# Two chunks at a time in the core of a gated linear attention: another order of its small products

**Profile.** One profiled execution on the slowest core, in us unless ns is written; L12 is line 12 of the kernel. 1 busy time (PEld: TensorE's weight loads), 2 busy tenths in 40 slices (PEclk: granted clock), 3 DMA queues, 4 the chain that ended last, 5 costly groups with the idle time before them and its releaser, 6 DMA issues.

```text
span 1020.2 us, 14070 instructions; the slowest of 8 cores (1010.3 to 1020.2 us)
## 1 busy us (share of the span) xinstructions
PE 848.0 (83%) x5544; PEld 704.4 (69%) x5544; DVE 688.0 (67%) x1191; ACT 466.5 (46%) x820; POOL 112.2 (11%) x119
## 2 busy tenths in 40 slices
PE   5999999999999989889999999999999996610000
PEld 5877578999999889657668899999978763200000
DVE  4585457777777888765335777777778554187588
ACT  4464355555555657775545655555564534010000
POOL 1000000000000027200000000000000001047770
PEclk9999999999999999999899999999999996665555
DMA  9455034666666536272005665666653439549994
GB/s 281 121 184 171 15 106 133 181 187 186 188 186 186 177 86 185 82 207 62 1 1 174 194 188 185 186 190 182 187 195 109 126 100 317 211 144 339 334 336 170
DMA packets 48194, 173.22 MB, mean 170 GB/s; under 512 B 5520, under 2 KB 6672, under 8 KB 47744
## 3 DMA queue, kind: packets, MB, share of 16 engines
q1 hardware_dynamic: 36528, 129.85, 42.2%
q0 software_dynamic: 10800, 39.33, 11.5%
q10 hardware_dynamic: 800, 3.14, 1.0%
HBM read 171.12 MB, written 0.13 MB: 168 GB/s over the span
## 4 chain that ended last, share of the span: by engine, by line
PE 65%; DVE 17%; issue 7%; ACT 6%; DMA 3%; another core or an unknown queue 1%; SPq 0%; ACTq 0%; DVEq 0%
PE ps L605 11%; PE ps L592 10%; PE ps L593 10%; PE ps L594 10%; PE ps L629 9%; DVE ring_lo L572 3%; DMA ring<-stream 3%; DVE xn L2265 2%; DVE x L2279 2%; PE ps L1058 1%; PE ps L1287 1%; PE ps L922 1%; PE ps L1032 1%; PE ps L858 1%
## 5 line engine op out<-in xcount | busy, mean ns | idle before, releaser
L592 PE MATMUL ps<-ffn_x_hi,ffn_hi 128*128 128x256 f32 x704 | 198.4, 282 | 2.3 <-DVE ffn_x_lo L471 2.3
L593 PE MATMUL ps<-ffn_x_lo,ffn_hi 128*128 128x256 f32 x704 | 198.5, 282 | 0.0
L594 PE MATMUL ps<-ffn_x_hi,ring_lo 128*128 128x256 f32 x704 | 198.3, 282 | 0.0
L572 DVE TENSOR_TENSOR ring_lo<-ring,ffn_hi 128x1024 fp32r<-128x1024 f32 x132 | 157.5, 1221 | 0.0
L565 ACT ACTIVATE ffn_hi<-ring 128x1024 fp32r<-128x1024 f32 x132 | 138.6, 1053 | 38.8 <-PE ps L605 38.8
L592 PEld LDWEIGHTS ps<-ffn_x_hi,ffn_hi 128*128 128x128 f32 x704 | 133.2, 189 | 4.8 <-issue 3.0
L593 PEld LDWEIGHTS ps<-ffn_x_lo,ffn_hi 128*128 128x128 f32 x704 | 132.7, 188 | 1.8
L594 PEld LDWEIGHTS ps<-ffn_x_hi,ring_lo 128*128 128x128 f32 x704 | 133.1, 189 | 0.0
L1342 ACT ACTIVATE arena<-ps,prm 128x256 f32<-128x256 f32 x88 | 49.7, 565 | 137.0 <-PE ps L594 136.8
L572 DVE TENSOR_TENSOR ring_lo<-ring,early_hi 128x1024 fp32r<-128x1024 f32 x53 | 69.1, 1310 | 45.3 <-ACT early_hi L565 45.0
L1316 PE MATMUL ps<-x,cst 128*32 128x256 f32 x16 | 1.9, 634 | 115.8 <-DVE x L2279 115.8
(11 more groups left out here) (539 smaller groups left out, 1925.2 us busy)
## 6 DMA issues: line engine op xcount, KB each, us to landing
ring<-stream SPq DMA_DIRECT2D x241, 512.0 KB, 4.2
arena<-stream POOLq DMA_DIRECT2D x8, 512.0 KB, 7.7
prm<-params SPq DMA_DIRECT2D x1, 1124.0 KB, 12.6
cst<-consts SPq DMA_DIRECT2D x1, 1033.0 KB, 15.8
x<-x_in ACTq DMA_DIRECT2D x2, 512.0 KB, 5.3
arena<-keys ACTq DMA_DIRECT2D x1, 1024.0 KB, 8.6
early<-stream POOLq DMA_DIRECT2D x2, 512.0 KB, 16.6
arena<-arena SPq DMA_DIRECT2D x4, 128.0 KB, 4.1
```

Of the source, the lines that this page charges most:

```text
L572: nc.vector.tensor_tensor(ring_lo[:, n % RING, :], ring[:, n % RING, :], W_HI[name][tile % HI].bitcast(F32), ALU.subtract).then_inc(lo_ok, 1)
L592: nc.tensor.matmul(ps[:, bank, 0:width], w_hi[:, c, :], x_hi[:, c, :], start=(c == 0), stop=False)
L593: nc.tensor.matmul(ps[:, bank, 0:width], w_hi[:, c, :], x_lo[:, c, :], start=False, stop=False)
L594: last = nc.tensor.matmul(ps[:, bank, 0:width], w_lo[:, c, :], x_hi[:, c, :], start=False, stop=(c == KC - 1))
```

**Starting point.**

- median of 3 runs: 1020.95 us (1020.32 to 1021.82)
- profiled execution's own time: 1022.05 us
- its span, slowest core (core 1): 1020.2 us
- all cores' spans: 1010.3 to 1020.2 us
- busy over the span: PE, VectorE, ScalarE: 83%, 67%, 46%
- PE, 109 to 117 us / 120 to 126 us: busy 8.00 us of 8.00 / 6.00 of 6.00
- PE weight load, same stretches: busy 3.95 us / 1.89 us
- DMA share, 109 to 126 us: 0.00
- granted TensorE clock, 100 to 175 us: 1.00

**Task.**

```python
def step(state, inp):
    q_, k_, v_, g_ = inp
    b = jnp.cumsum(g_, axis=2)
    o_inter = jnp.einsum('bhtk,bhkv->bhtv', q_ * jnp.exp(b), state)
    ...
    att = jnp.einsum('bhtk,bhsk,bhtsk->bhts', q_, k_, decay)
    o_intra = jnp.einsum('bhts,bhsv->bhtv', att, v_)
    b_last = b[:, :, -1:, :]
    new_state = state * jnp.exp(b_last[:, :, 0, :, None]) + jnp.einsum(
        'bhsk,bhsv->bhkv', k_ * jnp.exp(b_last - b), v_)
    return new_state, o_inter + o_intra
```

**Change tried.** The products of chunks 0 and 1 are issued head by head, an even chunk's and an odd chunk's in turn: first the key-value products, then the local ones. Then come the third chunk's key-value products and the state products of chunk 1, then the local products of chunks 2 and 3 in turn, and last their state products in turn, behind a single wait for the last state. VectorE waits for `go_done` only ahead of the third update. The local product's start flag is now set once for each bank's first head.

```diff
-            for c in range(2):
-                for h in range(GH):
+            def chunk_local(c, h):
+
+                t, rows = c // 2, 64 * (c % 2)
+                return nc.tensor.matmul(chunk_out(c, h), attv[rows:rows + GC, h * TT + t, :], vv[rows:rows + GC, t, h * GDV:(h + 1) * GDV],
+                                        start=(h % 2 == 0), stop=(c == 0 and h % 2 == 1))
+
+            def chunk_state(c, h):
+
+                return nc.tensor.matmul(chunk_out(c, h), qbv[:, h, c * GC:(c + 1) * GC], stv[:, c % 2, h, :], start=False, stop=(h % 2 == 1))
+
+            for h in range(GH):
+                for c in range(2):
                     last = chunk_kv(c, h)
-                last.then_inc(kv_done, 1)
-            for c in range(NCH):
-                t, rows = c // 2, 64 * (c % 2)
-                if c == 2:
-                    pe.wait_ge(state_ok, 1)
-
-                    for h in range(GH):
-                        last = chunk_kv(c, h)
-                    last.then_inc(kv_done, 1)
-                if c:
-                    pe.wait_ge(state_ok, c)
-                for h in range(GH):
-                    last = nc.tensor.matmul(chunk_out(c, h), attv[rows:rows + GC, h * TT + t, :],
-                                            vv[rows:rows + GC, t, h * GDV:(h + 1) * GDV], start=True, stop=(c == 0))
-                    if c:
-                        last = nc.tensor.matmul(chunk_out(c, h), qbv[:, h, c * GC:(c + 1) * GC], stv[:, c % 2, h, :],
-                                                start=False, stop=True)
-                last.then_inc(go_done, 1)
+                    if h == GH - 1:
+                        last.then_inc(kv_done, 1)
+            for h in range(GH):
+                for c in range(2):
+                    last = chunk_local(c, h)
+                    if c == 0 and h == GH - 1:
+                        last.then_inc(go_done, 1)
+            pe.wait_ge(state_ok, 1)
+            for h in range(GH):
+                last = chunk_kv(2, h)
+            last.then_inc(kv_done, 1)
+            for h in range(GH):
+                last = chunk_state(1, h)
+            last.then_inc(go_done, 1)
+            for h in range(GH):
+                for c in range(2, 4):
+                    chunk_local(c, h)
+            pe.wait_ge(state_ok, 3)
+            for h in range(GH):
+                for c in range(2, 4):
+                    last = chunk_state(c, h)
+                    if h == GH - 1:
+                        last.then_inc(go_done, 1)
...
             for c in range(NCH - 1):
                 dve.wait_ge(kv_done, c + 1)
-                if c:
-                    dve.wait_ge(go_done, c)
+                if c == 2:
+                    dve.wait_ge(go_done, 2)
```

**Outcome.** The edit saved 0.7% of the run time.

| | before | after |
|---|---|---|
| median of 9 runs each | 1021.82 us | 1015.21 us |
| ratio, 95% interval | | 0.993 (0.991 to 0.9951) |
| profiled execution's own time | 1022.05 us | 1013.53 us |
| its span, slowest core (core 1 in both) | 1020.2 us | 1011.7 us |
| median span of the cores 0 to 3 / 4 to 7 | 1015.1 / 1014.4 us | 1007.6 / 1008.1 us |

The kernel became faster by 6.6 us, with an interval of 5.0 to 9.2 us. The last row of the table is the better ruler. The spans of the cores of one execution differ by up to 10 us, but this stretch takes 27.95 to 27.97 us on all eight cores before, and 20.94 or 20.95 us on seven of eight after; the eighth comes at the end. The stretch lost 7.01 us, and 7.01 / 1021.82 is 0.69%. So the gain of this stretch alone accounts for the ratio of the times, within its interval: nothing shows that what lies behind it became longer or shorter.

The account below looks back on a forecast made before the run. TensorE was taken to bound the stretch; its forty products were to end 8.7 us earlier, at about 118 us, with about 7.1 us saved after VectorE's chain. Forecast 1014.2 us, range 1012.5 to 1017.3.

Parts of the forecast that it names:

- A gain here shifts all that follows: TensorE's forty small products, 106.75 to 126.7 us: transfers idle, weight ring full, so a gain should move everything behind them.
- Row halves overlap as column halves do: Alternating halves in 32 of 40 products: 0.11 us a record in place of 0.18, as for column halves.
- VectorE hides a part: Behind chunk two, VectorE's queue reaches the reciprocal at about 121.5 us: about 7.1 of TensorE's 8.7 us saved.
- A product among its own kind: TensorE's small fp32 products in a run of one kind: 2.94 / 8 = 0.37 us each.
- the cost of a change of shape: Where local and state products alternate: 0.2 us lost per change; nearly all 24 changes go, some 4.5 us.
- the alternating blocks: First two key-value sets 1.8 us, their local products 2.0, last two chunks' local and state products 1.9 + 2.0.
- The two groups of eight records: Third key-value set and second chunk's state products on TensorE: 1.6 + 1.7 us, ending at 114.0.
- The fallback: TensorE's small products: 6 us remain if row halves do not overlap, 3.8 if no halves overlap.
- The slower way: Each change of half drains the array like a change of shape: some 2 us longer, 1023 us; slower had chance 0.02.

**Why the prediction was right.**

It gave 1014.2 us from 1020.95, 6.75 us less; measured were 1015.21 from 1021.82 us, 6.6 us less. That the two agree to 0.15 us is luck, as the interval of the measured gain goes from 5.0 to 9.2 us. The better test is the stretch: the prediction's sum gave 7.1 us (it doesn't say why the forecast took 6.75 of them), and measured were 7.01.

**The main cause.** TensorE works through forty small fp32 products in the first mixer's core, and did so in 11.39 us instead of 19.86 us. Two things made it faster. Products of one shape now follow one another, and even and odd chunks alternate on the two halves of the array, so that two products run in the time of one. With the products grouped by shape, but all four of one half ahead of the four of the other, the stretch from the first key-value product to the output projection fell from 27.96 to 23.12 us; with the halves in turn as well it is 20.95 us. The first step isn't the shapes alone, as some records of the two halves overlap in that order too. By count, an estimate, the changes of shape make 2.9 us of TensorE's 8.47, and the overlap of the halves the other 5.6. Of the 8.47 us, 1.46 did not count, because VectorE's queue became the last to finish; with two weight splits moved into one of its waits the stretch fell to 19.49 us.

**A gain here shifts all that follows.** As far as the times can show it, it did. Transfers stood still in this stretch (on core 1 a DMA share of 0.00 before and after), and the ratio of the times, 0.993 (0.991 to 0.9951), fits the 7.01 us of 1021.82.

**Row halves overlap as column halves do.** The prediction expected this and said that no row showed it. The key-value products of chunks 0 and 1 sit on different row halves and all columns, and their sixteen records took 1.93 us in place of 2.86 from start to start. The Trainium skill says on the page "TensorE: Matmul & The Clock Gate", in the section "Part 3: Packing small matmuls — row/col tiling", that products on different tiles of the array run concurrently. Here the trace agrees, for row halves, column halves and both at once: a product in turn costs 0.215 us, one among its own kind 0.43.

**VectorE hides a part.** The prediction followed VectorE's queue behind the second chunk (third state update, scaling of the first token tile, three weight splits) to the second tile's reciprocal, and let only 7.1 of TensorE's 8.7 us count. Measured were 7.0 of 8.5. Here two errors cancelled. The queue began 7.80 us after the first key-value product, 0.45 later than forecast. It took 7.10 us (115.00 to 122.10), where the forecast allowed 7.4, although its own terms, 1.65 + 1.9 + 3 x 1.2, add up to 7.15.

**Two terms were wrong in size, against each other.** A product among its own kind was put at 0.37 us, out of a line of sixteen key-value records in 2.94 us. That line hides an overlap: the records of chunk 0 and chunk 1 sit on different halves and run together where the two groups meet. In a run of one half a record starts every 0.215 us, a product every 0.43 us. With the base too low, the cost of a change of shape came out too high, 0.2 us instead of 0.15 (0.58 us for four records with a change in front, 0.43 without). The prediction counted 24 changes, nearly all to go, for 4.5 us. In the order of issue there are 26 before and 6 after, so that by count they account for about 20 x 0.145 = 2.9 us of TensorE's 8.47; the other 5.6 are left for the overlap of the halves. The sum stood because the prediction timed the alternating blocks with a pace from the same kernel, and these came out at 1.9 us each, where 1.8 to 2.0 was forecast. The two groups of eight records took 1.9 us each too, and not 1.6 and 1.7. So the saving was right, and its split between the two causes was not.

**The fallback stays untested.** Had no halves overlapped, 3.8 us were to remain. With the products grouped but the halves not in turn 4.84 remained, but there halves still overlap where two groups meet. A kernel with no overlap at all was not run. Since the changes of shape make only 2.9 us by count, 3.8 looks too high, but no run shows it.

**The slower way** was that each change of half costs as much as a change of shape. It did not happen: sixteen records with the halves in turn take 1.9 us, the time of eight of one half. Its price was also added up wrongly. 32 products at 0.57 us and 8 at 0.37 are 21.2 us, which is 1.3 and not 2 us more than the 19.86 before.

**What to carry to other kernels.**

Small products that fill half of the array want two orders at once: all of one shape together, and the two halves in turn. Take the cost of one from records that use the same half, for a line that mixes the halves already shows some of the overlap. Then look at which engine takes over as the last one: here 1.46 of the 8.47 us that TensorE gained were held back by where VectorE did its spare work, and moving that work brought them back in the stretch.

**What the runs showed of the hardware.**

- Products of different halves need not be written in turn to overlap. With eight records of one half and then eight of the other, four of each ran together at the border, and the sixteen took 2.79 us, where eight of one half take 1.9. There the first record of the second half started at 120.51 us, ahead of records of the first half that the kernel issues before it, the last of which started at 121.15.
- A change of shape costs 0.15 us even when the new product writes another bank than the old one, and even when the halves alternate: four records in alternating halves took 0.58 us with a change of shape each time, and 0.43 without.
- On one core, core 7 of the profiled execution after the change, the stretch took 21.83 us and not 20.95. TensorE had been idle for 1.82 us ahead of the second tile's transposes, as on the other cores, whose stretch is 20.94 or 20.95 us at a granted clock of 1.00. Here the clock fell to 0.50, the lower of the two levels, 1.2 GHz (columns: stretch, its length, busy time of PE, PE weight load, VectorE, ScalarE and GpSimd with records, granted clock, DMA share, GB/s):

```profile
118.20:121.40 3.20, 1.25 (x9) 0.85 (x9) 3.16 (x9) 1.97 (x9) 0.00 (x0) 1.00 0.00 0
121.40:122.60 1.20, 1.20 (x7) 1.06 (x5) 1.20 (x6) 1.20 (x6) 0.00 (x0) 0.72 0.00 0
122.60:123.80 1.20, 1.20 (x4) 0.93 (x4) 1.20 (x6) 0.46 (x2) 0.00 (x0) 0.50 0.00 0
```

  The filler products, which nobody reads, ran at that level and held up the projection by 0.88 us. It was seen on this core alone, of the forty core traces of the five changed kernels. With two weight splits moved into VectorE's wait TensorE is idle for 0.40 us at that place, and there was no such fall. Why one core fell and the others did not stays open.
